# RWKV projection: order of the gate step on VectorE, and where the first four weight tiles are fetched and split

**Profiler page.** How to read it: one execution, slowest core, us unless ns; L and a number is a source line. 1 busy time by engine, 2 the same in 40 slices (tenths; PEclk the granted TensorE clock), 3 DMA queues, 4 the chain that set the end, 5 groups by cost and what they waited for, 6 DMA issues and landing times. The chain is left out here.

```text
span 1926.4 us, 38254 instructions
## 1 busy us (share of the span) xinstructions
PE 1604.9 (83%) x16905; PEld 1364.1 (71%) x16905; DVE 646.5 (34%) x1012; ACT 467.4 (24%) x709; POOL 231.2 (12%) x324
## 2 busy tenths in 40 slices
PE   3999994886798899798999869979769839999991
PEld 3999994775787788688888747767558725555550
DVE  5111125443354454444545321011310332222224
ACT  4232222224354454322222110010310311111111
POOL 0000002000211111100000000000000043444532
PEclk7999996777899899899999889999779759999996
DMA  4323200001322222100000052331024068999953
GB/s 142 105 86 93 86 24 1 0 0 34 100 70 66 71 75 65 65 3 4 4 3 4 3 178 78 109 110 44 0 58 174 1 241 322 354 369 381 348 228 141
DMA packets 131271, 204.16 MB, mean 106 GB/s; under 512 B 23698, under 2 KB 106091, under 8 KB 122683
## 3 DMA queue, kind: packets, MB, share of 16 engines
q1 hardware_dynamic: 110198, 174.51, 25.7%
q0 software_dynamic: 20624, 27.48, 4.1%
q10 hardware_dynamic: 308, 0.09, 0.0%
HBM read 241.02 MB, written 27.56 MB: 139 GB/s over the span
## 5 line engine op out<-in xcount | busy, mean ns | idle before, releaser
L327 PE MATMUL ps<-rounded,mix_hi 128*128 128x272 f32 x640 | 185.3, 290 | 17.6 <-DVE mix_lo L352 17.6
L250 PE MATMUL ps<-arena,ring 128*128 128x272 f32 x768 | 181.6, 399 | 19.6 <-DMA ring<-in_wo_x 10.8
L328 PE MATMUL ps<-rounded,mix_hi 128*128 128x272 f32 x640 | 186.0, 291 | 0.0
L329 PE MATMUL ps<-rounded,mix_lo 128*128 128x272 f32 x640 | 185.4, 290 | 0.0
L250 PEld LDWEIGHTS ps<-arena,ring 128*128 128x128 f32 x768 | 147.7, 193 | 53.0 <-DMA ring<-in_wo_x 10.9
L929 PE MATMUL ps<-rounded,rw_hi 128*128 128x272 f32 x560 | 171.0, 305 | 16.2 <-DVE rw_lo L919 16.2
L2260 PE MATMUL ps<-arena,ring 128*64 128x256 f32 x1536 | 177.5, 384 | 0.0
L930 PE MATMUL ps<-rounded,rw_hi 128*128 128x272 f32 x560 | 167.3, 299 | 0.0
L931 PE MATMUL ps<-rounded,rw_lo 128*128 128x272 f32 x560 | 166.6, 298 | 0.0
L2260 PEld LDWEIGHTS ps<-arena,ring 128*64 128x64 f32 x1536 | 106.5, 137 | 54.8 <-issue 5.0
L327 PEld LDWEIGHTS ps<-rounded,mix_hi 128*128 128x128 f32 x640 | 121.8, 190 | 18.0 <-DVE mix_lo L352 18.0
(11 more groups left out here) (411 smaller groups left out, 2810.5 us busy)
## 6 DMA issues: line engine op xcount, KB each, us to landing
arena<-in_expert_w_gate SPq DMA_DIRECT2D x32, 1024.0 KB, 11.6
arena<-in_expert_w_up SPq DMA_DIRECT2D x32, 1024.0 KB, 13.8
arena<-in_expert_w_down SPq DMA_DIRECT2D x32, 1024.0 KB, 10.8
ring<-in_w_in SPq DMA_DIRECT2D x20, 1024.0 KB, 5.3
ring<-in_w_in SPq DMA_DIRECT2D x35, 512.0 KB, 3.9
ring<-in_w_out SPq DMA_DIRECT2D x4, 1024.0 KB, 12.8
ring<-in_wk_x SPq DMA_DIRECT2D x4, 1024.0 KB, 5.2
ring<-in_wv_x SPq DMA_DIRECT2D x4, 1024.0 KB, 5.2
```

The source lines that it names most:

```text
L250: mm = pe.matmul(ps[:, 4 * s + 2 * o + h, 0:HALF], ring[:, s, k, o * P:(o + 1) * P], arena[:, x + k, 1 + h * HALF:1 + (h + 1) * HALF], sta ...
L327: pe.matmul(out, hi[:, k], xh, start=(k == 0), stop=False)
L328: pe.matmul(out, hi[:, k], xl, start=False, stop=False)
L329: mm = pe.matmul(out, lo[:, k], xh, start=False, stop=(k == FT - 1))
```

**Starting point.**

| | us |
|---|---|
| median of 3 runs | 1939.52 |
| lowest and highest of them | 1926.91, 1949.22 |
| the profiled execution | 1928.12 |
| its span | 1926.4 |
| PE busy in the span | 1604.9 (83%) |
| DVE busy | 646.5 (34%) |
| ACT busy | 467.4 (24%) |
| POOL busy | 231.2 (12%) |
| RWKV projection, from first to last instruction | about 486 to 808 |

**Task.**

```python
p = u @ lp['w_in']
hq, hf, hi, hg, pr, gate_a, gate_b = jnp.split(p, cuts, axis=-1)
...
sp, buf_new = token_shift(pr, buf, lp['rwkv_mu'])      # p_t + (p_{t-1} - p_t) * mu
r, k, v, xw, xa, xg = jnp.split(sp, rcuts, axis=-1)
w_log = -softplus(-(w0 + tanh(xw) @ w2)) - 0.5;  decay = exp(-exp(w_log))
a_icl = sigmoid(a0 + xa @ a2)
g_out = sigmoid(xg) @ g2
kk = k * k_k, normalised per head;  k_mod = k * (1 + (a_icl - 1) * k_a)
o_r, s_r_new = rwkv7_scan(r, decay, k_mod, v, -kk, kk * a_icl, s_r)
bonus = sum(r * k_mod * r_k) per head
o_r = (groupnorm(o_r) * ln_g + ln_b + bonus * v) * g_out
merged = sigmoid(gate_a) * o_h + sigmoid(gate_b) * o_r     # o_h: HGRN2 branch
```

**Patch.** First, on DVE `gates_out(f)` stands in the turn of tile f's own gate unit (i = 3), and no longer in the turn of r of tile f+1. The turn of i = 3 had nothing but `make_lo` before.

Second, the first four weight tiles of the RWKV projection are loaded by SP at the start of the HGRN stage, into the ring. Tiles 0 and 1 are split in that stage as well: ACT writes their high parts between the last prompt chunk and the sample chunk, DVE their low parts behind the sample chunk. HGRN's scratch starts 2048 words further on, because the high parts lie at the start of `scr`. In the projection the loads 0 to 3 and the splitting of 0 and 1 are gone, and increments of the semaphores by ACT (five) and DVE (one) stand in their place at the start.

```diff
--- before.py
+++ after.py
@@ -552,7 +552,11 @@
 
 
 
-        room = Room(scr[:, :], SCR)
+        SUB = P
+        first_raw = [shaped(ring_flat, s * FT * SUB, (FT, SUB)) for s in range(4)]
+        first_lo = [rounded(f"first_lo{s}", ring_at + 4 * s * FT * SUB, FT, SUB)[:, :, :] for s in range(2)]
+        first_hi = [rounded(f"first_hi{s}", scr_at + 4 * s * FT * SUB, FT, SUB)[:, :, :] for s in range(2)]
+        room = Room(scr[:, 2 * FT * SUB:SCR], SCR - 2 * FT * SUB)
         k_s, eb, enb, q16, kinv, kh16, q32, kh32, q64, kh64, v_s = (room.take(FT, CH) for _ in range(11))
         e32, e64 = room.take(FT, 2), room.take(FT)
         sc, sc32 = room.take(2, 4, CH), room.take(4, CH // 2)
@@ -599,6 +603,15 @@
 
         def over_half(k):
             return e32[:, :, k:k + 1].to_broadcast([P, FT, CH // 2])
+
+        lora_tiles = -(-LORA // P)
+
+        def sub_cols(n):
+
+            if n < lora_tiles:
+                return COL_RWKV + 3 * D + n * SUB
+            f, i = (n - lora_tiles) // 4, (n - lora_tiles) % 4
+            return (COL_RWKV + i * D if i < 3 else COL_GATES + D) + f * SUB
 
         def hgrn_act(act, c, cur, nxt):
             n, m = counts(act, c)
@@ -765,6 +778,9 @@
             def _(sp):
 
                 heads = "h k v -> k h v"
+                for n in range(4):
+                    c0 = sub_cols(n)
+                    sp.dma_start(first_raw[n], w_in.rearrange("(k p) n -> p k n", p=P)[:, :, c0:c0 + SUB]).then_inc(S[f"h_raw{n}"], 16)
                 sp.wait_ge(S["h_state"], NCH + 1)
                 sp.dma_start(O["hgrn_prompt"][0, 0].rearrange(heads, h=HEADS), state[:, :, :]).then_inc(S["h_state_out"], 16)
                 sp.wait_ge(S["h_state_out"], 16)
@@ -772,6 +788,8 @@
                 sp.wait_ge(S["h_state"], NCH + 2)
                 sp.dma_start(O["hgrn_sample"][0, 0].rearrange(heads, h=HEADS), state[:, :, :]).then_inc(S["h_state_out"], 16)
                 sp.wait_ge(S["h_state_out"], 32)
+                for n in (2, 3):
+                    sp.wait_ge(S[f"h_raw{n}"], 16)
 
             @block.scalar
             def _(act):
@@ -782,6 +800,9 @@
                 with act.Fori(0, NCH - 1) as c:
                     hgrn_act(act, c, True, True)
                 hgrn_act(act, NCH - 1, True, True)
+                for n in range(2):
+                    act.wait_ge(S[f"h_raw{n}"], 16)
+                    act.copy(first_hi[n], first_raw[n]).then_inc(S["h_first_hi"], 1)
                 hgrn_act(act, NCH, True, False)
 
                 act.wait_ge(S["h_o_kept"], NCH + 2)
@@ -809,6 +830,9 @@
                 hgrn_dve(dve, NCH - 1, True, True)
                 dve.wait_ge(S["h_state_in"], 16)
                 hgrn_dve(dve, NCH, True, False)
+                for n in range(2):
+                    dve.wait_ge(S["h_first_hi"], n + 1)
+                    dve.tensor_tensor(first_lo[n], first_raw[n], first_hi[n].bitcast(F32), ALU.subtract).then_inc(S["h_first_lo"], 1)
                 dve.wait_ge(S["h_o_kept"], NCH + 2)
                 for f in range(FT):
                     o, gate = arena[:, B2 + f, 1:1 + N], arena[:, B5 + f, 1:1 + N]
@@ -843,13 +867,10 @@
 
 
         AH, RH, BH, ACC, KH, GL = B2, B3, B4, B5, B6, H
-        SUB = P
-        lora_tiles = -(-LORA // P)
         NSUB = lora_tiles + 4 * FT
         x_hi, x_lo = rounded_x[H], rounded_x[XN]
-        w_raw = [shaped(ring_flat, s * FT * SUB, (FT, SUB)) for s in range(4)]
-        w_lo = [rounded(f"rw_lo{s}", ring_at + 4 * s * FT * SUB, FT, SUB)[:, :, :] for s in range(4)]
-        w_hi = [rounded(f"rw_hi{s}", scr_at + 4 * s * FT * SUB, FT, SUB)[:, :, :] for s in range(2)]
+        w_raw, w_hi = first_raw, first_hi
+        w_lo = first_lo + [rounded(f"rw_lo{s}", ring_at + 4 * s * FT * SUB, FT, SUB)[:, :, :] for s in (2, 3)]
         low_end = 2 * FT * SUB
         VW = (NCH + 1) * CH
         v_all = shaped(scr[:, :], low_end, (FT, VW))
@@ -867,13 +888,6 @@
         mu = cb[:, MU:MU + 27]
         shift_cols, shift_rows = rows_a, rows_b
 
-        def sub_cols(n):
-
-            if n < lora_tiles:
-                return COL_RWKV + 3 * D + n * SUB
-            f, i = (n - lora_tiles) // 4, (n - lora_tiles) % 4
-            return (COL_RWKV + i * D if i < 3 else COL_GATES + D) + f * SUB
-
         def shifted(q):
 
             if q < lora_tiles:
@@ -893,8 +907,7 @@
             return arena[:, base + f, 1:1 + N]
 
         def load_sub(sp, n):
-            if n >= 4:
-                sp.wait_ge(S["g_used"], n - 3)
+            sp.wait_ge(S["g_used"], n - 3)
             c0 = sub_cols(n)
             sp.dma_start(w_raw[n % 4], w_in.rearrange("(k p) n -> p k n", p=P)[:, :, c0:c0 + SUB]).then_inc(S[f"g_raw{n % 4}"], 16)
 
@@ -1119,15 +1132,18 @@
             @block.sync
             def _(sp):
                 for n in range(NSUB):
-                    load_sub(sp, n)
+                    if n >= 4:
+                        load_sub(sp, n)
                     if n >= lora_tiles and (n - lora_tiles) % 4 == 0:
                         load_lora(sp, (n - lora_tiles) // 4)
 
             @block.scalar
             def _(act):
-                make_hi(act, 0)
+                for s in range(4):
+                    act.sem_inc(S[f"g_raw{s}"], 16)
+                act.sem_inc(S["g_hi"], 2)
                 for n in range(NSUB + 1):
-                    if n + 1 < NSUB:
+                    if 2 <= n + 1 < NSUB:
                         make_hi(act, n + 1)
                     if n == 0:
                         continue
@@ -1212,6 +1228,7 @@
 
             @block.vector
             def _(dve):
+                dve.sem_inc(S["g_lo"], 2)
                 dve.tensor_scalar(omu, mu, -1.0, 1.0, ALU.mult, ALU.add).then_inc(S["g_omu"], 1)
                 for s in range(2):
                     dve.memset(raw_t[s][:, 0:1], 0.0).then_inc(S["g_edges"], 1)
@@ -1219,9 +1236,8 @@
                 dve.memset(v_all[:, :, N:VW], 0.0).then_inc(S["g_pads"], 1)
                 dve.memset(arena[:, B2:B2 + 3 * FT, 1 + N:BW], 0.0).then_inc(S["g_pads"], 1)
                 dve.memset(arena[:, B6:B6 + FT, 1 + N:BW], 0.0).then_inc(S["g_pads"], 1)
-                make_lo(dve, 0)
                 for n in range(NSUB + 1):
-                    if n + 1 < NSUB:
+                    if 2 <= n + 1 < NSUB:
                         make_lo(dve, n + 1)
                     if n == 0:
                         continue
@@ -1235,15 +1251,14 @@
                     if i < 3:
                         shift(dve, q_of(f, i))
                     if i == 0:
-                        if f:
-                            gates_out(dve, f - 1)
                         scan_decay(dve, f)
                     if i == 1:
                         keys(dve, f)
                     if i == 2:
                         key_norm(dve, f)
                         decayed(dve, f)
-                gates_out(dve, FT - 1)
+                    if i == 3:
+                        gates_out(dve, f)
 
         S.end_stage()
 
```

**Outcome.** Faster: a run takes 3.4% less time than it did.

| | before | after |
|---|---|---|
| the four runs of each, us | 1926.91, 1939.52, 1941.38, 1949.22 | 1869.9, 1870.09, 1876.11, 1876.3 |
| median, us | 1940.45 | 1873.1 |
| profiled execution, us (span) | 1928.12 (1926.4) | 1869.9 (1868.2) |
| RWKV projection, first instruction to next stage, us | 321.8 | 268.6 |

The change makes the kernel faster. The ratio is 0.9659, 95% interval 0.9598 to 0.972. Between the two profiled executions the gain is 58.2 us, between the medians of four 67.

The account below looks back on a forecast made before the run. The prediction took the RWKV projection to be bound by PE plus what holds PE up; waits 29.7, low clock 16.3 and start 6.4 sum to 52.4 us, taken from 1935.9 for 1883.5 us, range 1866 to 1904.

Parts of the forecast that it names:

- The waits: RWKV projection: PE's seven 4.24 us waits ahead of L985 go entirely once the gate step moves; 29.7 us gained.
- The low clock after them: RWKV projection: matmuls after each of seven PE gaps run at low clock; this goes too, 16.3 us gained.
- The start: Start of RWKV projection: first matmul no longer waits for load, cast and subtraction; 6.4 us gained.
- The choice of 0 between 0 and 2.6 us for the clock of the first unit: First unit of the projection: still starts at the low clock, so 0 gained there of a possible 2.6 us.
- Things taken as free: Casts and subtractions in HGRN, extra loads, moved scratch, and later races such as L998's 0.9 us margin: counted as 0.
- The sum: Whole change: 29.7+16.3+6.4=52.4 us gained.
- The base: Starting time of the whole kernel: mean of four known executions, 1935.9 us, giving the forecast of 1883.5 us.
- Rival 1: RWKV projection: waits go but other short holes keep the clock low; gain 36.1 us, 1899.8 us; chance 0.07.
- rival 4: RWKV projection: PE without pauses is held at the low clock for long, making the kernel slower; chance 0.02.
- Rival 2: RWKV projection: each tile gives back 1 to 2 us at L998 or an L919; gain 41, 1894.5 us; chance 0.07.
- Rival 3: RWKV projection: the 4.24 us belong to a load or program issue; only 6.4 us gained, 1929.5 us; chance 0.03.

Follow-up runs that it names:

- filler kernel: Kernel before, with 30 unread matmuls on PE ahead of each of the seven waiting L985; 1907.96 us, ratio 0.9893.
- kernel before with the HGRN filler: Kernel before, with 10 unread matmuls on PE in each HGRN chunk ahead of the wait for the next chunk's v; 1890.19 us.
- prefetch-only kernel: Changed kernel with the gate step put back in its old place, only loads and splits moved; 1935.58 us, ratio 0.9984 to the kernel before.
- gates-only kernel: Kernel before with only the gate step moved, loads and splits left in the projection; 1877.21 us, ratio 0.9735.

**Why the prediction was right.**

- **The waits, 29.7 us.** Right: 7 x 4.24 are gone, and of a possible new one nothing is to be seen. The cause, inferred from the 0.1 us between L1093 and L985 where the view said "issue", is shown by the delays put on DVE: with 3.0 us nothing happens, with 6.06 PE waits 2.6.
- **The low clock after them, 16.3 us.** Right; the filler kernel gives it alone as 16.5. It differs between executions: in the kernel before with the HGRN filler the stage was 320.5 us, 1.3 less than in the first profile. The seven distances are 30.04 to 30.06 us where the sum had 30.12.
- **The start, 6.4 us.** Right: 6.38 us from the stage's start to the first matmul (6.48 less 0.10), and 6.9 in the stage of the prefetch-only kernel. The choice of 0 between 0 and 2.6 us for the clock of the first unit holds nearly: the changed kernel has 0.57 in its first 6.5 us where before had 0.54. By the Trainium skill, TensorE: Matmul & The Clock Gate, Part 1: The HAM clock gate, a burst after an idle stretch starts cold; the trace agrees, with 0.59 and 0.43 us a matmul behind 9.87 us of idle time in place of 0.29.
- **Things taken as free.** The casts and subtractions in HGRN cost nothing (187.70 for 187.80 us), nor do the 2 MB of loads and the moved scratch. The head sums (L998 before, L1011 now) kept their margin: L1076 on DVE ends at 526.22 and L1011 starts at 527.13, 0.9 us later as before. One reading of the prediction was wrong and nothing hangs on it: L1095 ends 1.54 us after L1093 starts (664.32+0.79-663.57); the 2.3 us are L1097's end.
- **The sum, 52.4 us, against 53.2 in the stage.** Off by 0.8. When both kernels have the steady HGRN stage the gain is 51.7 us in the stage and 49 to 51 in the time.
- **The base, 1935.9 us.** This is the term that was off. I took the mean of four executions as the base and the spread of 22 us as something without a cause. It has at least one: the HGRN stage runs in different rhythms of the clock. By the median of 43 executions, 1929.6, the forecast would have been 1877.2 us, so 6.3 of the 10.4 us are the base; the other 4.1 lie inside the scatter of the changed kernel's own executions (1869.08 to 1894.6 in eight), and that the forecast came this near is in part luck: the measured gain of 67 us is 15 more than the sum. From the profiled execution, 1928.12-52.4=1875.7 would have been 2.6 us off the median. That HGRN's rhythm made the upper times of the kernel before is likely but not seen: its profile and those of the three kernels made from it without fillers in HGRN have the stage at 187.7 or 187.8 us, and the two long ones (204.4 and 210.9 us) are of kernels that fetch and split in HGRN. For it speaks that the filler in HGRN alone narrows the kernel before from 1916.82 to 1949.22 (43 executions) to 1888.05 to 1893.23 (four). Whether the fetches and casts make the long rhythm more frequent is not tested; at 1935 or above were 6 of 10 prefetch-only executions and 18 of 43 of before, too few to tell.
- **The rivals.** Rival 1 (the clock does not come back) and rival 4 (low for long) fall with the 0.98 of the stage and the 1.00 from the first L998 to the last tile's (512.83 to 723.22). Rival 2 (a chain behind gives back 1 to 2 us a tile) falls with 30.06 us a tile. Rival 3 (nothing but 6.4 us) falls with the gates-only kernel, which has 46.7 us in the stage without the prefetch.

**What to carry to other kernels.**

Price an idle gap of PE from the distance between repetitions of the loop, not from the row of the wait: here 29.7 us of waits cost 46. A step whose inputs are ready long before its place in its engine's order can stand in the first idle time of that engine behind them, and how far it may slip is the distance to the engine that wants it: here 3.5 us. Before a base is taken from a few runs, look in the stages for the one that scatters; a difference of 7 us drowned in it here, and the same 7 us are plain in the window of the stage.

**What the runs showed that I had not expected.**

- The HGRN stage, whose own work the change leaves as it was, loses more to the clock than the projection did. It ran in 186.5 to 187.8 us in most profiles, 204.4 and 210.9 in two, at clocks of 0.69 to 0.60, with the same 1472 matmuls. Ten unread matmuls in each chunk's gap, about 1.3 us of work at the full clock, brought it to 156 us and the kernel from 1873.1 to 1839.55, with executions 2 us apart in one series and 7 in the other.
- Idle times of 2.6, 3.1 and 4.2 us of PE all lowered the clock, but not at the same moment. In three profiles with 21 gaps of 4.2 us it was down when PE resumed in 20 (0.79 us for the first product); with seven gaps each of 3.1 and 2.6 us in three of seven, and in the others it fell during the next 1 us. In HGRN of the kernel before, one gap of 2.35 us was followed by products at the full clock (L697 2.05 us at 388.13) and the next by the same ones at the low clock (3.73 at 399.92). After 1.84 us it fell 1.2 us into the next work. What decides this moment these runs don't settle.
- Fillers are not always worth it: 58 and 66 of them in the two longest gaps of PE, 9 and 9.9 us, gave 2 us of stage time and nothing that the time shows (1839.99 for 1841.04 us).
